# Expert weights asked for through two DMA queues instead of one

**Profiler page.** The page is one execution under the profiler, slowest core; times in us unless marked ns, Lnnn a source line. Parts: engine busy times, 40 slices in busy tenths (PEclk is TensorE's granted clock), DMA queues, the critical chain, the costliest instruction groups (busy, mean ns, idle before and its releaser), DMA issues. The chain is left out here.

```text
span 2045.9 us, 23412 instructions
## 1 busy us (share of the span) xinstructions
PE 1764.2 (86%) x9292; PEld 900.2 (44%) x9292; DVE 778.8 (38%) x1913; ACT 425.2 (21%) x1005; POOL 295.6 (14%) x284
## 2 busy tenths in 40 slices
PE   9999997886765665568999999988999999999887
PEld 7779873452321111123554444433376544443332
DVE  3945177776667777854230000000134300000002
ACT  2481122322122112223220000000124200000001
POOL 0000033443434444441000000000000000000000
PEclk9999998897787668779999999999999999999999
DMA  7237379999999999997899999999976899999997
GB/s 260 103 124 306 144 315 397 400 420 422 420 421 422 421 421 421 421 421 300 358 370 428 426 427 427 426 427 424 423 297 269 333 427 427 427 427 426 427 424 318
DMA packets 82303, 761.83 MB, mean 372 GB/s; under 512 B 9140, under 2 KB 10133, under 8 KB 18182
## 3 DMA queue, kind: packets, MB, share of 16 engines
q1 hardware_dynamic: 44518, 489.35, 57.6%
q0 software_dynamic: 37664, 270.84, 32.2%
HBM read 759.11 MB, written 1.05 MB: 372 GB/s over the span
## 5 line engine op out<-in xcount | busy, mean ns | idle before, releaser
L2752 PE MATMUL bank<-arena 128*64 128x512 f32 x3072 | 679.5, 597 | 39.0 <-DMA arena<-in_w_up 12.3
L1089 PE MATMUL bank<-arena 64*64 64x512 f32 x2016 | 327.2, 803 | 217.7 <-ACT arena L799 217.6
L2752 PEld LDWEIGHTS bank<-arena 128*64 128x64 f32 x3072 | 230.4, 137 | 472.9 <-issue 442.7
L592 POOL DMA_INDIRECT arena<-in_peer_uv,arena x256 | 284.4, 1111 | 622.2 <-PE bank L1089 304.7
L1463 DVE CUSTOM_DVE_ANT_0 arena<-arena 128x1024 f32<-128x1024 f32 x256 | 313.7, 1225 | 156.0 <-DMA arena<-in_peer_uv,arena 152.4
L1089 PEld LDWEIGHTS bank<-arena 64*64 64x64 f32 x2016 | 93.9, 179 | 431.0 <-ACT arena L799 249.7
L2897 DVE TENSOR_TENSOR arena<-arena,bank 128x512 f32<-128x512 f32 x32 | 22.0, 688 | 675.5 <-PE bank L2752 675.5
L848 PE MATMUL bank<-arena 128*128 128x272 f32 (+2 forms) x768 | 144.8, 349 | 0.2 <-ACT arena L618 0.2
L848 PEld LDWEIGHTS bank<-arena 128*128 128x128 f32 x768 | 126.2, 191 | 19.4 <-issue 2.5
L794 ACT ACTIVATE arena<-arena 128x4 f32<-128x4 f32 (+2 forms) x70 | 14.3, 205 | 467.4 <-DVE arena L1463 467.4
L1547 POOL DMA_DIRECT2D arena<-in_w_router x2 | 1.2, 576 | 555.0 <-POOLq L2584 522.8
(11 more groups left out here) (465 smaller groups left out, 1528.3 us busy)
## 6 DMA issues: line engine op xcount, KB each, us to landing
arena<-in_w_gate SPq DMA_DIRECT2D x60, 2048.0 KB, 33.5
arena<-in_w_down SPq DMA_DIRECT2D x56, 2048.0 KB, 30.8
arena<-in_w_up SPq DMA_DIRECT2D x56, 2048.0 KB, 29.9
arena<-in_w_in SPq DMA_DIRECT2D x12, 2048.0 KB, 9.2
arena<-in_w_up SPq DMA_DIRECT2D x16, 1024.0 KB, 39.7
arena<-in_w_down SPq DMA_DIRECT2D x16, 1024.0 KB, 27.0
arena<-in_w_out SPq DMA_DIRECT2D x2, 4096.0 KB, 18.4
arena<-in_w_gate SPq DMA_DIRECT2D x8, 1024.0 KB, 8.2
```

The lines of the kernel that those rows point to most:

```text
L592: nc.gpsimd.indirect_dma_start(SLOT[slot_of[j]], None, d["peer_uv"], bass.IndirectOffsetOnAxis(IDX[:, u % 4, k:k + 1], 0)).then_inc(s_row[ ...
L1089: m = pe.matmul(bank[banks[t][half]][to:to + HALF, :], DIAG[lo:lo + HALF, k + j, :], row[lo:lo + HALF, D + half * 512:D + (half + 1) * 512 ...
L2752: x = pe.matmul(bank[b][j * C:(j + 1) * C, :], operand[:, c, j * C:(j + 1) * C], RING[s % AHEAD][:, c % (DC // 2), j, :], start=(c == 0), ...
```

**Starting point.**

| what | value |
|---|---|
| time, median of 3 runs (lowest, highest) | 2049.7 us (2046.57, 2053.39) |
| the profiled execution: its time, its span | 2047.62 us, 2045.9 us |
| TensorE busy | 1764.2 us, 86% |
| ScalarE busy | 425.2 us, 21% |
| queue of SyncE and the other hardware queues | 489.35 MB, 57.6% of 16 engines' span |
| HBM traffic over the span | 372 GB/s |

**Computes.**

```python
def moe_ffn(h, expert, gate, w_gate, w_up, w_down):      # h: 256 tokens x 1024
    ...
    def expert_block(args):
        xblk, e = args
        return (jax.nn.silu(xblk @ w_gate[e]) * (xblk @ w_up[e])) @ w_down[e]
    ...
# per layer: w_gate, w_up, w_down of 16 experts, each 1024 x 1024 in f32
```

**Modification.** Pieces 8 to 11 (the down matrices) of every visit but a layer's first are no longer asked for by SyncE. ScalarE asks for them on its own queue, two after each of the two copies at the end of the visit before. `after_pass` does the same ahead of a further pass, for loads with more tokens on an expert than one pass holds.

```diff
+    DOWN = 8
...
-    def visits(eng, body, prologue=None, behind=None):
+    def visits(eng, body, prologue=None, behind=None, after_pass=None):
...
                 if behind:
                     behind(q - 1)
+                if after_pass:
+                    after_pass(q)
                 one_pass(q)
...
             def load(q, e):
                 for i in range(EARLY_SLOTS if isinstance(q, int) and e == 0 else 0, HALVES):
                     s = e * HALVES + i
+                    if i >= DOWN and not (isinstance(q, int) and e == 0):
+                        continue
...
         @block.scalar
         def _(act):
+            def down_loads(e, b):
+                for i in (DOWN + 2 * b, DOWN + 2 * b + 1):
+                    s = e * HALVES + i
+                    if s in TWO_PARTS:
+                        moe_load(K, act, layer, i, e, slice(0, QUARTER)).then_inc(s_w[s % AHEAD], 16)
+                        moe_load(K, act, layer, i, e, slice(QUARTER, DC // 2)).then_inc(s_w_rest[s], 16)
+                    else:
+                        moe_load(K, act, layer, i, e).then_inc(s_w[s % AHEAD], 16)
...
                 for b in range(2):
                     act.wait_ge(s_step, n * HALVES + (2 * b + 10))
                     a.activation(HID[:, b * 512:(b + 1) * 512], bank[b][:, :], ACT.Copy).then_inc(s_ye, 1)
-
-            visits(act, visit, packed_first)
+                    if not last:
+                        down_loads(e + 1, b)
+
+            def after_pass(q):
+                for b in range(2):
+                    down_loads(0, b)
+
+            visits(act, visit, packed_first, None, after_pass)
```

**Forecast.** The prediction took DMA transfers to bound the expert stages from a layer's second visit on. About 14 us for the last visit and 12 us in layer 0 gave 2049.7 + 26 = about 2076 us, range 2056 to 2094.

**Effect.** Change in run time: +2.0%.

| | before | after |
|---|---|---|
| median (lowest, highest) | 2048.13 us (2046.28, 2053.39), 4 runs | 2089.86 us (2086.34, 2091.74), 4 runs |
| ratio to before, 95% interval | | 1.0196 [1.0184, 1.0207] |
| span of the profiled execution | 2045.9 us | 2084.6 us |

The account below looks back on a forecast made before the run.

Parts of the forecast that it names:

- transfers bound the expert stages from the second visit on, and the change adds no bandwidth: Expert stages: DMA stays full at 427 GB/s; a visit takes 59 us of DMA against 44 us of expert matmuls.
- the two queues share the engines about equally: Expert stages: the next visit's down pieces compete with gate and up pieces wanted first, which land last in the last visit.
- The case in which the forecast would have come out at no change, an older queue served first: Expert stages: older queue first or uneven alternation keeps the old arrival order, about 2048 us; chance of the same 0.13.
- the last visit's whole down phase lies behind the end of the transfers: Last visit: down phase (13.97 us) plus an estimated 6 us follow the DMA's end, 20 us against 5, about 14 us later.
- a similar 12 us in layer 0: Layer 0's expert stage: same ring and order, an estimated 12 us lost, since the next stage starts from its result.
- waiting in mid-layer only moves arrivals and costs nothing more: Visits in mid-layer: waits there only shift when pieces arrive, with no further cost.

**Why the direction was right and the size too small.**

The main cause of the measured outcome: the change delivers the last down pieces of a layer ahead of gate and up pieces that are wanted first, at an unchanged total rate. When the transfers end, TensorE therefore has a whole down phase left instead of a few matmuls. It ended 23.5 us after the DMA share fell (2050 to 2073.5 us) where it had ended 4.8 us after it (2030 to 2034.75 us). The layers took 20.1 and 19.0 us longer, about the transfer time of the four down pieces of 2 MB that had come ahead of the last up piece (4 x 4.91 = 19.6 us). That the order does it, and not the second queue, is shown by a kernel with one queue that asks for down before up in the last visit alone: it took 2086.7 us where the kernel before took 2049.7 us beside it. The change had taken 2089.9 us against 2048.1 us.

Point by point:

- *Forecast: transfers bound the expert stages from the second visit on, and the change adds no bandwidth.* Right on bandwidth and for the end of a layer: the rate was 427 GB/s before and after, and the transfers took 419 us from the first ask for the second visit to the fall of the DMA share in both. The Trainium skill, "DMA: Bandwidth & Descriptors", section "Rules for kernel authors", says the same: issuing from several engines brings no bandwidth, since all run on the same DMA engines; the trace agrees. Not right from the second visit on. The DMA was full there, but before the change the first five visits of a layer end 51.0 us apart; in layer 1 TensorE was busy for 197.6 of 200 us (1660 to 1860 us) and first waited for a piece in the sixth visit (at 1888 us). Until then its own work set the pace, on pieces loaded ahead. With the change it first waited in the fourth visit (at 1810 us).
- *Forecast: the two queues share the engines about equally.* Right. In a late visit an up piece came 9.82 us after the one before it, twice 4.91 us. The case in which the forecast would have come out at no change, an older queue served first, was not seen.
- *Forecast: the last visit's whole down phase lies behind the end of the transfers: 20 us where 5 us stood, 14 us more in layer 1.* The mechanism was right; the term was too small. The forecast's own figures, 20 less 5, make 15 and not 14. Behind the last half piece of `w_up` stood 22.4 us, as the halves of the down phase and the add back wait for each other's copies (two waits of 0.7 to 0.8 us) and the second half of the add back comes last. That half piece also landed 1 us after the share had begun to fall. The layer lost 19.0 us.
- *Forecast: a similar 12 us in layer 0.* Too small: 20.1 us. The forecast named no row for taking less here than in layer 1. Layer 0 ends in the same ring and the same order, and nothing behind it hid the delay: from its last visit's end to the first of layer 1 it was 185.4 us, and 184.5 us before.
- *Forecast: waiting in mid-layer only moves arrivals and costs nothing more.* This step failed as a general statement, though it is not what made the sum too small. With all visits but the last on two queues the expert stages were 15.1 and 15.6 us longer than before (the kernel took 2089.2 us, part of that outside the stages). In the changed kernel the waits for gate and up in the fifth and sixth visit make TensorE up to 22 us late (layer 1's visits end at 216.8 and 279.9 us after the first visit's end, against 204.0 and 257.8 us). When the last visit starts it is 16 to 19 us late, that visit needs 55 us of work, and putting its order right cannot give the lateness back. But the two losses overlap and do not add up: the last visit alone on two queues made the stages 19.3 and 18.5 us longer (2086.0 us), and the other visits added less than 1 us a layer to that in the changed kernel. The second to the fourth visit alone cost nothing (ratio 1.0002 [0.9991, 1.0012]): TensorE was 1.5 us late or less after them, and the later visits, which wait for the transfers anyway, took that up.

Together: 39 us in the two stages against the 26 us forecast. The term for layer 1 was 5 us too small and that for layer 0 was 8 us too small; the last visit's order alone makes nearly all of both.

Not tried: two queues that keep the order of arrival to the end of a layer, for example halves of each piece on either queue.

**What to carry to other kernels.**

Where transfers bound a stage, the bytes' total sets when they end, and the order of arrival sets how much work is left then; ask in the order of use, and look at the last consumer's work behind the last landing. A second queue with prefetches for a later phase took half of the rate from what was wanted first here (9.82 us a piece in place of 4.91), and that was free only while the consumer was ahead of the transfers. A lateness that built up in the middle was made up again only where the consumer later waited for the transfers long enough: 1.5 us were, 19 us were not.

**What the runs showed of the hardware.**

TensorE's granted clock fell in the waits that the new order made. After a wait of 6.17 us in the changed kernel's fifth visit sixteen matmuls took 6.08 us in place of 3.65 us (mean granted clock 0.59 in 1865.4 to 1871.5 us), and in 2048 to 2050 us of the changed kernel's span, where eight matmuls followed a wait of 3.1 us, the granted clock was 0.50, the lower of its two levels (1.2 GHz). With one queue and down before up it was 0.50 in 2025 to 2030 us, inside a wait of 15 us. At the changed kernel's end little of this reached the time: the eight matmuls took 3.35 us in place of 1.94 us, TensorE still waited 0.28 us for the next piece behind them, and the last down phase ran at 1.00.
